# Feed-forward output by seven half-size products instead of eight

**Profile.** The page is one execution under the profiler, slowest core; times in us unless marked ns, Lnnn a source line. Parts: engine busy times, 40 slices in busy tenths (PEclk is TensorE's granted clock), DMA queues, the critical chain, the costliest instruction groups (busy, mean ns, idle before and its releaser), DMA issues.

```text
span 1496.9 us, 19989 instructions
## 1 busy us (share of the span) xinstructions
PE 1483.0 (99%) x6808; PEld 1235.4 (83%) x6808; DVE 847.7 (57%) x1294; ACT 675.6 (45%) x1019; POOL 796.9 (53%) x980
## 2 busy tenths in 40 slices
PE   9999999999999999999999999999999999999997
PEld 6888888888888888888888888888888888888886
DVE  7999997455555411169875655646655555511145
ACT  6887886433333322246573543635633333322243
POOL 5343344666666755457345253551666666755453
PEclk9999999999999999999999999999999999999999
DMA  4121111323222322243132322321232222332221
GB/s 179 57 71 55 43 56 59 111 99 98 98 98 98 126 99 97 86 163 105 56 141 99 109 90 90 134 99 43 85 113 91 96 92 98 120 111 97 93 79 63
DMA packets 42838, 142.14 MB, mean 95 GB/s; under 512 B 4256, under 2 KB 10528, under 8 KB 42784
## 3 DMA queue, kind: packets, MB, share of 16 engines
q1 hardware_dynamic: 41248, 138.82, 27.2%
q10 hardware_dynamic: 1536, 2.61, 0.5%
HBM read 139.32 MB, written 2.10 MB: 94 GB/s over the span
## 4 chain that ended last, share of the span: by engine, by line
PE 96%; DVE 2%; ACT 1%; DMA 1%; issue 0%; POOL 0%; SPq 0%; POOLq 0%; DVEq 0%; ACTq 0%
PE bank L606 27%; PE bank L610 26%; PE bank L609 26%; PE bank L884 3%; PE bank L889 3%; PE bank L888 3%; PE bank L684 2%; PE bank L664 1%; PE bank L665 1%; PE bank L695 1%; PE bank L694 1%; DMA x<-in_xT 1%; PE bank L1037 0%; DVE sumsq L1126 0%; PE bank L667 0%
## 5 line engine op out<-in xcount | busy, mean ns | idle before, releaser
L552 POOL TENSOR_TENSOR wl<-raw,wh 128x256 fp32r<-128x256 f32 x752 | 617.4, 853 | 471.1 <-ACT wh L1712 471.1
L606 PE MATMUL bank<-xh,wh 128*128 128x512 f32 (+1 forms) x1160 | 451.6, 389 | 1.2 <-POOL wl L552 0.8
L610 PE MATMUL bank<-xh,wl 128*128 128x512 f32 (+1 forms) x1160 | 450.2, 388 | 0.0
L609 PE MATMUL bank<-xl,wh 128*128 128x512 f32 (+1 forms) x1160 | 449.9, 388 | 0.0
L1712 ACT ACTIVATE wh<-raw 128x1024 fp32r<-128x1024 f32 (+1 forms) x212 | 234.9, 1108 | 475.3 <-PE bank L606 387.6
L606 PEld LDWEIGHTS bank<-xh,wh 128*128 128x128 f32 x1160 | 217.9, 188 | 46.8 <-DVE xl L1132 1.7
L610 PEld LDWEIGHTS bank<-xh,wl 128*128 128x128 f32 x1160 | 217.9, 188 | 44.9
L609 PEld LDWEIGHTS bank<-xl,wh 128*128 128x128 f32 x1160 | 218.0, 188 | 43.8
L568 POOL TENSOR_TENSOR wl<-raw,wh 128x256 fp32r<-128x256 f32 x160 | 127.3, 826 | 190.6 <-ACT wh L1712 190.6
L1152 DVE TENSOR_TENSOR x<-x,bank 128x512 f32<-128x512 f32 x56 | 38.5, 687 | 251.1 <-PE bank L610 251.1
L610 PE MATMUL bank<-yh,wl 128*128 128x512 f32 x352 | 137.0, 389 | 0.0
(11 more groups left out here) (224 smaller groups left out, 2325.2 us busy)
## 6 DMA issues: line engine op xcount, KB each, us to landing
raw<-in_w SPq DMA_DIRECT2D x180, 512.0 KB, 3.2
raw<-in_w SPq DMA_DIRECT2D x32, 704.0 KB, 4.0
rc<-in_w SPq DMA_DIRECT2D x16, 512.0 KB, 4.1
w_end<-in_w SPq DMA_DIRECT2D x8, 512.0 KB, 4.2
rb<-in_w SPq DMA_DIRECT2D x8, 512.0 KB, 6.1
x<-in_xT SPq DMA_DIRECT2D x4, 512.0 KB, 7.2
pin<-in_pT ACTq DMA_DIRECT2D x2, 512.0 KB, 3.2
rotary<-in_consts ACTq DMA_DIRECT2D x1, 512.0 KB, 3.5
```

The source lines that it names most:

```text
L552: last = nc.gpsimd.tensor_tensor(wl[:, slot, cols], part[:, cols], wh[:, slot, cols].bitcast(F32), ALU.subtract)
L606: first = mm(out, ah_, bh_, start=start, stop=False, skip_group_check=True)
L609: mm(out, ah_, bl_, start=False, stop=False, skip_group_check=True)
L610: return mm(out, al_, bh_, start=False, stop=stop, skip_group_check=True)
```

**Timings so far.**

| what | value |
|---|---|
| time, median of 3 runs | 1498.66 us |
| the profiled execution's own time | 1498.81 us |
| its span in the trace | 1496.9 us |
| TensorE busy | 1483.0 us (99%) |
| VectorE busy | 847.7 us (57%) |
| ScalarE busy | 675.6 us (45%) |
| GpSimd busy | 796.9 us (53%) |
| matmuls of the feed-forward output, both layers | 3 x 352 of 512 columns |
| chain that ended last | TensorE 96%, VectorE 2% |

**Reference program.**

```
def conv_gated_ffn(h, w_in, conv_w, conv_b, w_out):
    a = h @ w_in
    gate, up = a[..., :FFN_DIM], a[..., FFN_DIM:]
    gpad = jnp.pad(gate, ((0, 0), (CONV_WIDTH - 1, 0), (0, 0)))
    conv = conv_b + sum(gpad[:, tap:tap + s] * conv_w[tap] for tap in range(CONV_WIDTH))
    return (jax.nn.silu(conv) * up) @ w_out
...
        x = x + conv_gated_ffn(rmsnorm(x, norm_ffn[i]), ffn_w_in[i], ffn_conv_w[i], ffn_conv_b[i], ffn_w_out[i])
        x = per_layer_embed(x, p[i], norm_pl[i], pl_w_gate[i], pl_w_proj[i])
```

**Change tried.** The product of w_out (1024 by 2816) and y (2816 by 512) is cut in two along every dimension: A11, A12, A21, A22 (first digit the half of the output features, second the even or odd chunks of the inner dimension) and Y11, Y12, Y21, Y22 (second digit the early or late 256 tokens). One level of Strassen's recursion, in Winograd's form, replaces the eight half-size products by seven: A11 Y11, A12 Y21, S1 = A21 + A22, S2, S3 and S4 from sums and differences of the blocks, and A22 with a combination of the Y. Each of the seven products has four pieces (one per 128 output features) of 11 blocks, 28 pieces in all. Each piece is 33 matmuls of 256 columns into half a bank. The left sums (16 per layer, 1,408 columns each), the low parts of 19 pieces, the low parts of the right-hand operands and the adding of products to x ("take") are VectorE's; the low parts of nine pieces are GpSimd's. Some weight blocks are loaded twice. The orders of work on SyncE, ScalarE and VectorE are written out piece by piece (VectorE's is shown). In the feed-forward input stage VectorE also makes sums and differences of the halves of y.

```diff
+PIECES = ([("A11", m) for m in range(K2)] + [("A12", m) for m in range(K2)]
+          + [(kind, m) for m in range(K2) for kind in ("S1", "S3")]
+          + [("S2", m) for m in range(K2)] + [("A22", m) for m in range(K2)] + [("S4", m) for m in range(K2)])
+PIECE = {piece: q for q, piece in enumerate(PIECES)}
+N_PIECES = len(PIECES)
+POOL_LOWS = (("A11", 0), ("A11", 1), ("A11", 2), ("A12", 1), ("A12", 3), ("S3", 1), ("S3", 3), ("S2", 3), ("A22", 3))
...
+            def piece_lows(layer):
+                for piece in POOL_LOWS:
+                    q = PIECE[piece]
+                    held = [blocked(part[:, piece_slot(layer, q), :]) for part in (wh, wl)]
+                    pool.wait_ge(f_high, f_count(layer, q))
+                    for b in range(0, FH, LOW_BLOCKS):
+                        part = slice(b, min(b + LOW_BLOCKS, FH))
+                        last = nc.gpsimd.tensor_tensor(held[1][:, part, :], piece_source(q)[:, part, :],
+                                                       held[0][:, part, :].bitcast(F32), ALU.subtract)
+                    last.then_inc(f_low_p, 1)
...
-            def ffn_out(layer):
-                n0, c0 = N_FFNOUT[layer], C_FFNOUT[layer]
-                with pe.Fori(0, KC // RING) as i:
-                    for u in range(RING):
-                        c = c0 + RING * i + u
-                        bank_free(c)
-                        for half in range(2):
-                            n = n0 + 2 * (RING * i + u) + half
-                            slot = slot_of(n0 + 2 * u + half)
-                            tile_ready(n, OTHERS_LOW * layer)
-                            for b in range(FH):
-                                f = half * FH + b
-                                if u == 0:
-                                    pe.wait_ge(y_low, layer * FC + f + 1)
-                                last = three(bank[u][:], *blk(slot, b), yh[:, f, :], yl[:, f, :], f == 0, f == FC - 1,
-                                             begins=b == 0)
-                        last.then_inc(chunk_done, 1)
+            def ffn_out(layer, norm):
+                right = {"A11": (xa_h, xa_l), "A12": (zh, zl), "S1": (ya_h, ya_l), "S3": (xa_h, xa_l), "S2": (zh, zl),
+                         "A22": (ya_h, ya_l), "S4": (xa_h, xa_l)}
+                ready = {"A12": 1, "S3": 2, "S2": 3, "A22": 4, "S4": 5}
+                before = {"S1": "A12", "S3": "A11", "S2": "S3", "A22": "S2", "S4": "S1"}
+                for q, (kind, m) in enumerate(PIECES):
+                    out = bank[m if kind in ("A12", "S1", "S4") else K2 + m][:, 0:HALF]
+                    opens = kind in ("A11", "A12", "S1")
+                    pe.wait_ge(*low_made(layer, kind, m))
+                    if kind == "A11":
+                        pe.wait_ge(rstd_ready, norm + 1)
+                        pe.wait_ge(sumsq_low, norm + 1)
+                    if kind == "A12":
+                        pe.wait_ge(chunk_freed, C_PL[layer] - K2 + m + 1)
+                    if kind in before:
+                        pe.wait_ge(f_freed, f_count(layer, PIECE[before[kind], m]))
+                    if kind in ready:
+                        pe.wait_ge(right_low, 5 * layer + ready[kind])
+                    high, low_ = right[kind]
+                    for k in range(FH):
+                        if q == 0:
+                            pe.wait_ge(y11_low, FH * layer + k + 1)
+                        elif (kind, m) == ("S1", 0):
+                            pe.wait_ge(t1_low, FH * layer + k + 1)
+                        last = three(out, *blk(piece_slot(layer, q), k), high[:, k, :], low_[:, k, :], opens and k == 0,
+                                     k == FH - 1, begins=k == 0, begun=f_begun)
+                    last.then_inc(f_prod, 1)
...
+            def out_stage(layer, norm):
+                def need(what, m, into):
+                    f_sem, count = f_load(layer, what, m, into)
+                    dve.wait_ge(f_sem, count)
+                def low_part(kind, m):
+                    q = PIECE[kind, m]
+                    held = [blocked(part_[:, piece_slot(layer, q), :]) for part_ in (wh, wl)]
+                    dve.wait_ge(f_high, f_count(layer, q))
+                    low(held[1], piece_source(q), held[0], f_low_v)
+                def sum1(m):
+                    other, into = (("r0", "r1"), ("r2", "r3"))[m % 2]
+                    need("A21", m, other)
+                    need("A22", m, into)
+                    vec.tensor_tensor(REGION[into], REGION[into], REGION[other], ALU.add).then_inc(f_sum1, 1)
+                def sum3(m):
+                    other = ("r0", "r2")[m % 2]
+                    need("A21", m, other)
+                    if m in (1, 2):
+                        need("A11 again", m, f"s{m}")
+                    else:
+                        dve.wait_ge(*low_made(layer, "A11", m))
+                    vec.tensor_tensor(REGION[f"s{m}"], REGION[f"s{m}"], REGION[other], ALU.add).then_inc(f_sum3, 1)
+                def sum2(m):
+                    need("A22 again", m, f"r{m}")
+                    dve.wait_ge(*low_made(layer, "S3", m))
+                    vec.tensor_tensor(REGION[f"s{m}"], REGION[f"s{m}"], REGION[f"r{m}"], ALU.add).then_inc(f_sum2, 1)
+                def sum4(m):
+                    need("A12 again", m, f"r{m}")
+                    dve.wait_ge(*low_made(layer, "S2", m))
+                    vec.tensor_tensor(REGION[f"s{m}"], REGION[f"s{m}"], REGION[f"r{m}"], ALU.add).then_inc(f_sum4, 1)
+                def right_lows(j, out, full, high, sign):
+                    dve.wait_ge(right_high, 5 * layer + j)
+                    if sign > 0:
+                        low(out[:], full, high[:], right_low)
+                    else:
+                        vec.scalar_tensor_tensor(out[:], full, -1.0, high[:].bitcast(F32), ALU.mult, ALU.subtract)\
+                            .then_inc(right_low, 1)
+                def t4():
+                    dve.wait_ge(right_low, 5 * layer + 3)
+                    vec.tensor_tensor(Y12, Y21, Y12, ALU.subtract).then_inc(t4_full, 1)
+                def take(kind, m):
+                    q = PIECE[kind, m]
+                    dve.wait_ge(f_prod, f_count(layer, q))
+                    if q:
+                        dve.wait_ge(f_freed, f_count(layer, q - 1))
+                    part = bank[m if kind in ("A12", "S1", "S4") else K2 + m][:, early]
+                    first, second = x[:, K2 + m, :], x[:, m, :]
+                    if kind == "A11":
+                        both = first.rearrange("p (a t) -> p a t", a=2)
+                        last = vec.tensor_tensor(both, both, part.unsqueeze(1).to_broadcast([P, 2, HALF]), ALU.add)
+                    elif kind == "S2":
+                        vec.tensor_tensor(first[:, late], first[:, late], part, ALU.add)
+                        last = vec.tensor_tensor(second[:, late], second[:, late], part, ALU.subtract)
+                    else:
+                        x_, cols, sign = {"S1": (second, late, ALU.subtract), "S3": (first, late, ALU.subtract),
+                                          "A22": (second, early, ALU.subtract), "S4": (first, late, ALU.add),
+                                          "A12": (first, early, ALU.add)}[kind]
+                        last = vec.tensor_tensor(x_[:, cols], x_[:, cols], part, sign)
+                    last.then_inc(f_freed, 1)
+                def x_lows(k):
+                    if k == K2 + 1:
+                        dve.wait_ge(*low_made(layer, "S4", K2 - 1))
+                    x_low_part(norm, k)
+                def squares(k):
+                    add_square(norm, k, k % 2, SQUARE_BESIDE[k % 2])
+                def p_lows():
+                    dve.wait_ge(*low_made(layer, "S4", 2))
+                    for q in range(PC):
+                        dve.wait_ge(p_high, layer * PC + q + 1)
+                        low(pinl[:, q, :], pin[:, q, :], pinh[:, q, :], p_low)
+                take("A11", 0)
+                right_lows(1, zl, Y21, zh, 1)
+                low_part("A11", 3)
+                take("A11", 1)
+                low_part("A12", 0)
+                take("A11", 2)
+                low_part("A12", 2)
+                take("A11", 3)
+                sum3(0)
+                sum1(0)
+                right_lows(2, xa_l, Y11, xa_h, 1)
+                low_part("S1", 0)
+                take("A12", 0)
+                take("A12", 1)
+                low_part("S3", 0)
+                take("A12", 2)
+                sum1(1)
+                sum3(1)
+                low_part("S1", 1)
+                take("A12", 3)
+                sum3(2)
+                right_lows(3, zl, Y12, zh, -1)
+                sum1(2)
+                sum1(3)
+                low_part("S1", 2)
+                sum3(3)
+                low_part("S3", 2)
+                sum2(0)
+                low_part("S1", 3)
+                sum2(1)
+                take("S1", 0)
```

(212 more changed lines are left out.)

145 lines of the change are left out of this document (113 added, 32 removed), and 6 rows, old and new, of the table LOADS.

**After the run.** Run time went up by 1.0%.

The changed kernel takes 1513.62 us (median of 4 runs, 1511.17 to 1517.8) against 1498.68 us before (4 runs, 1498.62 to 1498.77). The ratio is 1.0103, with a 95% interval of 1.0078 to 1.0127: slower by about 15 us, where 11 us less was forecast.

A forecast was written before the change was run, and what follows sets the result against it. The prediction took TensorE to bound the kernel where the change acts: 1498.7 us, less 17.4 of TensorE work, plus 6 of waits, gave 1487.3. It predicted 1487 us, range 1481.5 to 1496.

The forecast's parts named there:

- the 6 us that the forecast allowed for waits: TensorE's waits in the changed output stage, expected where VectorE is late: 3 us a layer, 6 in two.
- TensorE bounds the stage before: First feed-forward output before the change: TensorE busy for all of 117 us at full clock, so fewer columns pay at once.
- the floor of 110.9 us a layer: Feed-forward output: 924 matmuls of 256 columns, 0.120 us apart, take 110.9 us instead of 119.6; floor near 1481.3.
- VectorE's work: VectorE in the output stage: 104 us per layer for lows, sums, takes and squares, about 112 with contention from GpSimd.
- as full as TensorE: VectorE in the output stage: about 112 us of work in a stage of 111.
- 8 us or so: Contention beside GpSimd in the output stage, from a 512-column low at 946 ns instead of 687: 8 or so added to VectorE.
- GpSimd's own nine lows: GpSimd in the output stage: nine lows of about 4.8 us each (five times 870 ns and a rest), 43 us.
- the end: After S4, squares, lows of x and projections crowd, making VectorE late; before, each had a 15 us chunk to hide in.
- The other place named: In the output stage, VectorE expected late in the takes of S1 and S3 that free banks for S2.
- The strongest way to the other side: GpSimd and VectorE slow each other all stage; TensorE waits for each piece, 13 us a layer; near 1507; slower 0.09.
- 17.4 us less work for TensorE: Feed-forward outputs: an eighth less arithmetic saves TensorE only 8.7 us a layer, 17.4 in two.

**Why the prediction was wrong.**

The main cause of the measured outcome: TensorE waited 11.2 us in layer 0 and 8.0 us in layer 1 for the low part of one weight piece, the second of the product S3, which GpSimd made in 13.5 and 10.7 us instead of 4, because an unbroken row of VectorE instructions beside it kept it out. With this one low on VectorE instead, the kernel took 1504.3 us instead of 1513.6. It is not the whole of the outcome: the projections behind the stage grew by 7.6 us, and they alone use up more than the 6 us that the forecast allowed for waits.

- Right: TensorE bounds the stage before (busy for all of 117 us), and the new matmuls of 256 columns start 0.12 us apart. The four pieces of the first product took 15.83 us for 132 matmuls (0.120 each). So the floor of 110.9 us a layer was sound: with that low on VectorE and two late loads cut to one block of eleven (its sums then hold other numbers) the stage took 113.7 us, of which 2.3 were waits.
- About right: VectorE's work. It was put at 104 us a layer and 112 with contention; the trace has 102.4 us busy in a stage of about 125. But "as full as TensorE" was not what went wrong; VectorE sat idle for a fifth of the stage, waiting for highs (7.6 us) and loads (11.8 us in three waits, layer 0).
- Wrong, and the step that failed: GpSimd beside VectorE was priced as a slowing of VectorE alone, from the 946 ns that a 512-column low took instead of 687, "8 us or so" spread over the stage, and 3 us of TensorE's waits a layer. GpSimd's own nine lows were put at 4.8 us each, 43 us, with nothing for being kept out; they took 64.9 us in layer 0, from 4.0 to 13.5 us each. What matters is who is kept out, where, and how long: VectorE's instructions had grown from 512 to 1,408 and 2,816 columns (1.6 and 3.1 us), GpSimd's stayed at 256, and it got in once for each of VectorE's. The length alone does not decide it: with VectorE's instructions cut to 512 columns GpSimd was kept out longer, 14.1 us at one stretch, and the kernel took 1530.3 us. The waits inside the output stages of the two layers were 11.8 and 8.6 us. The Trainium skill, SBUF — State Buffer, section "Who interferes with whom", says that a VectorE instruction with two inputs in SBUF contends with a GpSimd instruction that reads SBUF, and, in its section "SBUF: two separate sides", that the shared pair of ports is a lock held for the whole instruction, not a split of bandwidth. The trace of the changed kernel agrees: GpSimd's first instruction of 256 columns took 3.46 us beside VectorE's of 3.08 us, and each of the next four 2.1 us beside one of VectorE's.
- Left out: the loads. VectorE stood 3.9 us for two loads just ahead of that piece, which could be issued only at 543.1 us, when VectorE had made the low of the operand that lay in their place, and had landed at 551.5. With the two loads cut to one block alone the kernel took 1506.4 us, and the low on GpSimd still took 12.0 us: the load made the low late, VectorE beside it made it long. Both edits together gave 1496.9 us, still 9.6 us above the forecast and above its range, as the projections took 16.8 and 16.1 us. The two are not simply additive parts of one wait, as the next piece was late too (4.1 us with the low moved, 0.5 with the loads cut as well).
- Left out: the clock. After the 11.2 us wait the matmuls ran 0.21 us apart, the 1.2 GHz level, for 3.5 us, then 0.12 (2.4 GHz); after the 8.0 us wait for 6.0 us. Some 16 and 28 matmuls at 0.09 us more each cost 1.5 and 2.6 us. The cost does not go by the length of the wait: with the low moved to VectorE, a wait of 4.1 us was followed by 5.8 us at the lower level.
- Half right: the end. It was said that squares, lows and projections would crowd behind the last product. They did, and it cost more than the whole allowance: the projection grew from 11.3 to 15.2 and 15.0 us, 7.6 us in all, nearly half of what the span grew by. TensorE waited there 3.9 us for the takes of the last products and 2.4 us for copies of the projection. Taking one product sooner, on top of the two edits, did not help (1499.3 against 1496.9 us): ScalarE stood for a weight load ahead of the last high of x, and VectorE behind it. No run gave the projection its length back, so its cause stays open. The other place named, the takes that free banks for S2, did not hold TensorE.
- The strongest way to the other side that was named, waits for each piece through the two engines slowing each other, was the right pair of engines. It was not each piece: 19.2 of the 20.4 us of waits for GpSimd's lows of pieces hung on one piece.

In sum: 17.4 us less work for TensorE was forecast to be reduced by 6 us of waits; it met 20.4 us of waits for GpSimd's lows, 6.3 in the projections, and some 4 us of the lower clock behind the two long ones. Together that is some 31 us. Without them the two layers' output stages and projections would take twice 110.9 and twice 11.33 us, 244.5; they took 277.6, 33.1 more, so about 2 us are spread over smaller things.

**What to carry to other kernels.**

When work moves to VectorE, look at where it now runs without a gap, not at its busy share alone: GpSimd beside it may get in only between its instructions (13.5 us for a low of 4), or not at all (14.1 us for one instruction of 0.72), so a low with a deadline belongs, in such a stretch, on VectorE itself (1504.3 us against 1513.6). Cutting VectorE's instructions shorter is no remedy by itself (1530.3 us). One large instruction on GpSimd instead of six brought that low down to 5.8 us, but VectorE stood for it and the time fell by 2.1 us only. And price the stage behind the change too: one that hid its work under 15 us chunks may have no cover when the chunks are 4 us.

**What the runs showed of the hardware.**

A run of VectorE instructions with both inputs in SBUF can hold GpSimd out across the boundaries of the instructions: one GpSimd instruction of 256 columns, 0.72 us by itself, took 14.07 us beside 24 of VectorE's of at most 0.68 us, none of which was slowed. The lock held for one instruction, as the Trainium skill, SBUF — State Buffer, section "SBUF: two separate sides", has it, does not give this by itself: here VectorE kept the way through all 24, with GpSimd waiting. In the changed kernel, with instructions of 1.6 us, GpSimd got in between each pair, and VectorE's took 2.14 us. In layer 1 of the kernel with the cut instructions one GpSimd instruction stood for 5.70 us and then both took turns, 1.0 to 1.2 us for most instructions; it was let in where VectorE's next start lay 0.05 us later than at the other such places. What decides between the two is open.

```profile
1368.96 5.70 POOL L693 TENSOR_TENSOR wl<-s,wh 128x256 fp32r<-128x256 f32 x1 [17.37 <-ACT wh L2057]
...
1374.05 1.16 DVE L1338 TENSOR_TENSOR y<-y 128x512 f32<-128x512 f32 x1
```

GpSimd's piece of 1,408 columns takes 3.2 us in one instruction when it is let in at once (below, with one instruction for each piece) and 4.0 in six with VectorE out of the way.

```profile
533.92 3.24 POOL L693 TENSOR_TENSOR wl<-s,wh 128x1408 fp32r<-128x1408 f32 x1 [4.17 <-ACT wh L2043]
```
